# Adding up the squares of a norm in fp32 ahead of the cross-partition sum, on an eight-core Trainium2 kernel

## The chip, the cores and the metric

The kernel runs on all 8 cores of one Trainium2 chip, the same program on each with other tokens; the cores do not talk to each other. The metric is the device time in microseconds (us) of the slowest core. Before the change three runs took 2461.28, 2456.74 and 2459.48 us, median 2459.48. Engines are TensorE (PE), VectorE (DVE), ScalarE (ACT), GpSimd (POOL) and SyncE (SP, which here only issues DMAs).

## The reference

One inference step of a four-layer model with D = 1024 on context tokens and noisy latent tokens. Layers 0 and 2 are attention, layers 1 and 3 a Conformer convolution; each is followed by a squared-ReLU MLP, and every sub-layer is entered through an RMS norm with a shift and a scale.

```python
def rms_norm(x, g):
    xf = x.astype(jnp.float32)
    y = xf * lax.rsqrt(jnp.mean(xf * xf, axis=-1, keepdims=True) + RMS_EPS)
    return (y * g.astype(jnp.float32)).astype(x.dtype)

def sq_relu_mlp(h, w_up, w_down):
    return jnp.square(jax.nn.relu(h @ w_up)) @ w_down

for l in range(DEPTH):
    hp = modulate(rms_norm(xp, norm_g[l, 0]), sh1c, sc1c)
    yp = attention or conv_module(hp, ...)
    xp = xp + g1c * yp
    hp = modulate(rms_norm(xp, norm_g[l, 1]), sh2c, sc2c)
    xp = xp + g2c * sq_relu_mlp(hp, w_up[l], w_down[l])
y_prompt = rms_norm(xp, final_g)      # the same for the latent tokens xs
```

The change touches the mean of `xf * xf` over the 1024 channels.

## The kernel before

**Tiling.** A core holds 1536 tokens, feature-major: `xT` is 128 partitions x 8 chunks x 1536 tokens in fp32, `hT` the normed copy in bf16. Tokens go in three tiles t = 0, 1, 2 of 512; a chunk c of 128 channels of one tile is a 128x512 operand. Weights stream through a ring of three buffers, filled by loads that POOL issues; a piece's buffer is loaded anew when the last matmul that reads it is done (`drop_piece`).

**The order of work** is written out by `make_plan`: `p.add(engine, ...)` appends an instruction to an engine's list, and each engine runs its list strictly in order, with semaphore waits on what it needs. Two lists postpone work: `late` (an entry runs after so many calls of `tick`) and `later` (each `tick(rate)` takes up to `rate` entries).

**A norm** runs like this, for a tile: whenever a residual (`resid`, VectorE, L1425) has completed a chunk of `xT`, ScalarE squares it into one of six bf16 slots `sq` (L1225; tile 2 of attention has buffers of its own, `sq_early`, L1232). Some groups of matmuls later TensorE multiplies the squares by a 128x128 matrix of ones (`nsum`, L1038) and accumulates the 8 chunks in a PSUM bank: the sum over all channels, on every partition. Then ScalarE makes Ln and Exp of it (L1240, L1246), and 8 norm multiplications on VectorE (`nmul`, L1416), each followed by a scale and shift on ScalarE (`normed`, L1261; L1255 for the final norm), come out of the `later` list. The norm's bank is held from `norm_begin` on; the other banks take turns.

**The two places.** In the second half of the down projection (`mlp`, `hf == 1`), pieces 4 and 5 are run for all tiles, then pieces 6 and 7 tile by tile, so that tile 0's norm can finish while tile 1's products run. A group here is 16 matmuls of 128x512. At attention's output (`oprod`, groups of 8 matmuls) tile 2 is computed inside the last head pair's steps, and tiles 0 and 1 afterwards; the MLP then takes tiles in the order 2, 0, 1. The norm after a convolution also goes through `norm_begin`, and it is computed as before the change.

**POOL** issues ring loads, loads of modulation weights (`ada_load`) and of bias tables, casts keys and values, and takes a part of the convolution's layer norm (L1630, L1640). All that in one list, in order.

Of the kernel before, what the change touches and what calls it, by code (L numbers as in the profile page):

```python
# [292 lines left out]
def make_plan():  # L293
# [64 lines left out]
    def norm_begin(l, k, banks=(5, 6, 7)):  # L358
# [5 lines left out]
        return {"nid": nid, "banks": list(banks), "cnt": [0] * NT}  # L364

    def norm_chunk(ctx, c, t, source, lag=3, over=None):
        l, k = ctx["nid"]
        s = p.turn("sq")
        p.add("act", "squares", "sq", (l, k, c, t), s, source, over)
        p.n["sq_slot", s] = ("nsum", l, k, c, t)  # L370
        p.late.append([lag, lambda: norm_sum(ctx, c, t, s)])

    def norm_sum(ctx, c, t, s):
# [7 lines left out]
        p.add("pe", "products", "nsum", (l, k, c, t), s, b, n, p.freed[b] if n == 0 else None)  # L381
        if n == 7:
# [35 lines left out]
    def mlp(l, order):  # L418
# [3 lines left out]
        for hf in range(2):  # L422
# [19 lines left out]
            if hf == 1:  # L442
                ctx = norm_begin(l + 1, 0)
# [32 lines left out]
    def attention(l, arriving=None):  # L476
# [205 lines left out]
        ctx = norm_begin(l, 1)  # L682
        for fch in range(8):
# [216 lines left out]
def build_program():  # L900
# [63 lines left out]
    stg = [cut(big, 61440 + 2048 * n, 2048, F32) for n in range(4)]  # L964
    sq_early = [cut(big, 61440 + 1024 * n, 1024, BF16) for n in range(8)]
# [30 lines left out]
    def tensor_program(e, sems):  # L996
        w = Waits(e, sems)
        for job in plan.todo["pe"]:
# [32 lines left out]
            elif kind == "nsum":  # L1031
                s, b, n, freed = job[2:]
                w.wait_ge(*at[("sq",) + key])
                w.wait_ge(*at["sel",])
                if freed:
# [3 lines left out]
                         start=(n == 0), stop=(n == 7)).then_inc(sems["products"], 1)  # L1039
# [326 lines left out]
    def vector_program(e, sems):  # L1366
        w = Waits(e, sems)
        for job in plan.todo["dve"]:
# [151 lines left out]
            elif kind == "lnvar":  # L1520
# [3 lines left out]
                                       op1=ALU.subtract).then_inc(sems["ln_var"], 1)  # L1524
            elif kind == "lnsub":
# [24 lines left out]
    def pool_program(e, sems):  # L1550
        w = Waits(e, sems)
        for job in plan.todo["pool"]:
# [58 lines left out]
            elif kind == "pads":  # L1611
# [7 lines left out]
                e.memset(u5[:, :, a:z], 0.0).then_inc(sems["pads"], 1)  # L1619
            elif kind == "lnsub":  # L1620
# [167 lines left out]
```

## Time and profile before

| | |
|---|---|
| median of three runs | 2459.48 us |
| the profiled execution | 2459.26 us, span 2457.7 us on its slowest core (2443.3 to 2457.7 over the cores) |
| TensorE | 2319.0 us busy (94%) |
| VectorE | 1469.0 us (60%) |
| ScalarE | 1323.7 us (54%) |
| POOL | 278.8 us (11%) |
| mean granted TensorE clock | 0.983 on the slowest core |
| residual, L1425 | 288 x 749 ns |
| norm multiplication, L1416 | 216 x 683 ns |
| square, L1225 | 200 x 623 ns |
| normed chunk, L1261 | 192 x 803 ns |
| Ln, L1240, and Exp, L1246 | 27 x 681 ns, 27 x 602 ns |
| sum of squares, L1038 | 216 matmuls of 128x512 |

The span runs from the first to the last instruction. A matmul's own duration (379 ns) is longer than its distance to the next (about 216 ns at the full clock), since matmuls are pipelined: costs are read from distances. Where two instructions of a group stand in one row, the time is that of the run. A granted clock of 1.00 is TensorE at 2.4 GHz; 1.2 GHz is the lower level, and a mean between them says how much of a stretch was spent at each.

### The profile page before, as it was taken

The page shows a single profiled execution, that of the slowest core. Times are in us where ns is not written, and L with a number is a line of the kernel's source. Part 1 is how long each engine was busy: PE and PEld are TensorE (multiplying, and loading weights), DVE is VectorE, ACT ScalarE, POOL GpSimd, SP SyncE. Part 2 cuts the span into 40 slices and gives each one's busy share as a digit, 9 for nine tenths or more (in the row PEclk, how much of TensorE's full clock was granted, in tenths as well). Part 3 has the DMA queues.
Part 4 walks back from the last instruction along what each step waited for, and adds up shares of the span by engine and source line. Part 5 has one row for each costly group of instructions (what it writes and reads, how often), then busy time and mean ns, then how long its engine had stood idle before and what let it go on. Part 6 is the DMA issues. An engine that isn't in the chain of part 4 may idle for free.

```text
span 2457.7 us, 41660 instructions; the slowest of 8 cores (2443.3 to 2457.7 us)
## 1 busy us (share of the span) xinstructions
PE 2319.0 (94%) x14828; PEld 1094.9 (45%) x14828; DVE 1469.0 (60%) x2008; ACT 1323.7 (54%) x2106; POOL 278.8 (11%) x411
## 2 busy tenths in 40 slices
PE   2799989999999989999999998999999998999998
PEld 1344544444444534444444544444444454444443
DVE  1466766778446587769345776687853667532324
ACT  2455777657353577648244677674744446620324
POOL 2111101000001141100002110000000114000000
PEclk9899999999999989999999999999999998999999
DMA  9745716756323306596233442366641530232222
GB/s 185 167 107 126 142 36 113 129 105 110 61 44 73 65 18 107 97 147 121 48 65 110 109 103 44 69 110 105 108 71 19 98 65 18 52 52 52 52 52 103
DMA packets 74210, 212.44 MB, mean 86 GB/s; under 512 B 7436, under 2 KB 13708, under 8 KB 73880
## 3 DMA queue, kind: packets, MB, share of 16 engines
q0 software_dynamic: 49168, 169.30, 39.8%
q1 hardware_dynamic: 24840, 40.46, 4.9%
q8 instruction: 124, 2.03, 0.3%
q14 instruction: 78, 0.64, 0.1%
HBM read 332.73 MB, written 31.48 MB: 148 GB/s over the span
## 4 chain that ended last, share of the span: by engine, by line
PE 84%; DMA 5%; DVE 4%; ACT 3%; issue 3%; SPq 0%; POOL 0%; DVEq 0%; ACTq 0%; POOLq 0%
PE ps L1015 60%; PE ps L1064 12%; DMA ring<-wall 3%; PE ps L1146 3%; PE ps L1097 2%; PE ps L1125 2%; PE ps L1038 2%; PE ps L1128 2%; DVE scr L1455 2%; DMA xTs<-xT 1%; ACT hTs L1261 1%; DVE xTs L1425 1%; DMA scr<-big 1%; DVE big L1535 1%; PE ps L1182 0%
## 5 line engine op out<-in xcount | busy, mean ns | idle before, releaser
L1015 PE MATMUL ps<-hTs,ring 128*128 128x512 bf16 x4160 | 910.3, 379 | 13.4 <-ACT hTs L1261 7.6
L1015 PE MATMUL ps<-big,ring 128*128 128x512 bf16 x3072 | 678.7, 379 | 0.0
L1015 PEld LDWEIGHTS ps<-hTs,ring 128*128 128x128 bf16 x4160 | 406.4, 98 | 506.4 <-issue 21.8
L1015 PEld LDWEIGHTS ps<-big,ring 128*128 128x128 bf16 x3072 | 300.4, 98 | 361.3 <-issue 0.2
L1425 DVE SCALAR_TENSOR_TENSOR xTs<-ps,mod,xTs 128x512 f32<-128x512 f32 x288 | 213.7, 749 | 374.7 <-PE ps L1015 348.4
L1431 DVE TENSOR_TENSOR big<-big 128x512 bf16<-128x512 f32 x384 | 261.8, 690 | 173.0 <-ACT big L1270 168.0
L1270 ACT ACTIVATE big<-ps 128x512 f32<-128x512 f32 x384 | 224.1, 590 | 251.1 <-PE ps L1015 213.2
L1225 ACT ACTIVATE scr<-xTs 128x512 bf16<-128x512 f32 x200 | 121.6, 623 | 287.6 <-DVE xTs L1425 247.7
L1455 DVE SCALAR_TENSOR_TENSOR scr<-ps,vecs_s,scr 128x512 f32<-128x512 f32 (+1 forms) x320 | 194.8, 664 | 36.3 <-PE ps L1097 35.4
L1064 PE MATMUL ps<-hTs,ring 128*128 128x512 bf16 x768 | 193.8, 393 | 15.6 <-ACT hTs L1261 8.4
L1280 ACT ACTIVATE scr<-scr 128x1024 bf16<-128x1024 f32 (+1 forms) x160 | 147.2, 920 | 105.9 <-DVE scr L1455 105.9
L1215 ACT ACTIVATE ada_first<-ada_first 128x1024 f32<-128x1024 f32 x144 | 152.2, 1057 | 94.6 <-DVE ada_first L1399 73.8
L1559 POOL DMA_DIRECT2D ring<-wall x104 | 74.5, 717 | 1086.0 <-PE ps L1015 518.7
L1215 ACT ACTIVATE big<-big 128x1024 f32<-128x1024 f32 x144 | 152.2, 1057 | 76.4 <-DVE big L1399 73.4
L1399 DVE TENSOR_TENSOR ada_first<-big,scond_r 128x1024 f32<-128x1024 bf16 x144 | 175.5, 1219 | 21.9 <-DMA big<-wada 21.3
L1399 DVE TENSOR_TENSOR big<-big,scond_r 128x1024 f32<-128x1024 bf16 x144 | 175.5, 1219 | 0.0
L1416 DVE TENSOR_TENSOR scr<-xTs,ps 128x512 f32<-128x512 f32 x216 | 138.3, 683 | 47.4 <-ACT ps L1246 43.1
L1261 ACT ACTIVATE hTs<-scr,mod,coef 128x512 bf16<-128x512 f32 x192 | 141.5, 803 | 32.6 <-DVE scr L1416 32.6
L1125 PE MATMUL ps<-scr,big 128*64 128x256 bf16 (+3 forms) x1024 | 118.4, 275 | 1.9 <-ACT scr L1280 1.4
L1064 PEld LDWEIGHTS ps<-hTs,ring 128*128 128x128 bf16 x768 | 69.8, 100 | 110.4 <-issue 45.4
L1128 PE MATMUL ps<-scr,onesb 128*64 128x256 bf16 (+3 forms) x1024 | 113.8, 269 | 0.0
L1440 DVE COPY big<-ps 128x512 f32<-128x512 f32 x96 | 66.0, 687 | 74.7 <-PE ps L1064 65.0
(94 smaller groups left out, 1898.5 us busy)
## 6 DMA issues: line engine op xcount, KB each, us to landing
ring<-wall POOLq DMA_DIRECT2D x104, 1024.0 KB, 10.4
big<-wada POOLq DMA_DIRECT2D x72, 512.0 KB, 6.8
kTo<-big SPq DMA_DIRECT2D x48, 256.0 KB, 2.6
vo<-big SPq DMA_DIRECT2D x48, 256.0 KB, 2.1
scr<-tabs POOLq DMA_DIRECT2D x16, 736.0 KB, 8.6
yT<-scr SPq DMA_DIRECT2D x24, 256.0 KB, 2.1
xTs<-xT POOLq DMA_DIRECT2D x2, 2048.0 KB, 30.5
scr<-big SPq DMA_DIRECT2D x64, 54.0 KB, 7.3
```

The lines of the kernel that those rows point to most:

```text
L1015: ins = e.matmul(ps[b], lhsT=wv[:, kc, fc * fw:(fc + 1) * fw], rhs=src[:, kc, t * 512:(t + 1) * 512], start=(kc == 0), stop=(kc == nk - 1))
L1064: ins = e.matmul(ps[b], lhsT=lhsT, rhs=rhs, start=(kc == 0), stop=(kc == 7))
L1125: e.matmul(ps[b][64 * par:64 * par + 64, c0:c0 + n], lhsT=src[:, c, h * 64:(h + 1) * 64], rhs=pt[:, par, o:o + n], start=first, stop=True, ...
L1128: ins = e.matmul(ps[b][64 * par:64 * par + 64, 256 + c0:256 + c0 + n], lhsT=ones_b[:, 0:64], rhs=pt[:, par, o:o + n], start=False, stop=Tr ...
L1215: e.activation(out=ada_p[r % 2], in_=ada_p[r % 2], func=AF.Copy, accum_out=ada_acc[:, j % 2, 2 * (h % 2) + c, s_:s_ + 1]).then_inc(sems["a ...
L1261: e.activation(out=hT[:, c, t * 512:(t + 1) * 512], in_=ntmp[m % 3][:, :], func=AF.Identity, scale=coefs[l % 2][:, k, c, s_:s_ + 1], bias= ...
L1270: e.activation(out=relu_t[u % 3][:, :], in_=ps[b], func=AF.Relu).then_inc(sems["relu"], 1)
L1280: e.activation(out=pT[k % 4][:, :, 0:n], in_=zb[z % 2][:, :, 0:n], func=AF.Exp).then_inc(sems["probs"], 1)
L1399: e.tensor_tensor(out=ada_p[r % 2], in0=ada_w[h % 2][:, c, :], in1=scond_r[:, s_, :], op=ALU.mult).then_inc(sems["ada_mul"], 1)
L1425: e.scalar_tensor_tensor(out=out, in0=in0, scalar=mods[l % 2][:, g0 + fch, s_:s_ + 1], in1=out, op0=ALU.mult, op1=ALU.add).then_inc(sems[" ...
L1431: e.tensor_tensor(out=hid[:, (j % 4) * 4 + fc, t * 512:(t + 1) * 512], in0=relu_t[u % 3][:, :], in1=relu_t[u % 3][:, :], op=ALU.mult).then ...
L1455: e.scalar_tensor_tensor(out=zb[z % 2][:, :, o:o + n], in0=two[:, :, o:o + n], scalar=V("gate", 1, c * 4 + blk), in1=tab[hp % 2][:, :, o0: ...
```

## The change

`norm_begin` takes an `adder`. With `"dve"` (down projection) the squares of chunks 0 to 5 of a tile are added up in fp32 by VectorE, and the last add writes the total as bf16 into a slot of `sq`; TensorE sums that total and the squares of chunks 6 and 7: 3 matmuls instead of 8. With `"pool"` (attention's output) POOL adds chunks 0 to 6, and TensorE sums the total and chunk 7: 2 matmuls. An add is queued right behind the chunk's square; the total's `nsum` is due one tick later than a chunk's own. In the last down quarter `tick(4)` becomes `tick(2)`.

```diff
+        if ctx["adder"] and c <= 8 - ctx["total"]:
+            presum(ctx, c, t, s, lag)
+            return
         p.n["sq_slot", s] = ("nsum", l, k, c, t)
         p.late.append([lag, lambda: norm_sum(ctx, c, t, s)])
+
+    def presum(ctx, c, t, s, lag):
+        l, k = ctx["nid"]
+        first = ctx["held"][t]
+        if c == 0:
+            ctx["held"][t] = s
+            return
+        end = 8 - ctx["total"]
+        out = p.turn("sq") if c == end else None
+        p.add(ctx["adder"], "presum_" + ctx["adder"], "presum", (l, k, c, t), first if c == 1 else None, s, out)
+        for old in [s] + [first] * (c == 1):
+            if old is not None:
+                p.n["sq_slot", old] = ("presum", l, k, c, t)
+        if c == end:
+            p.n["sq_slot", out] = ("nsum", l, k, c, t)
+            p.late.append([lag + 1, lambda: norm_sum(ctx, c, t, out)])
...
-        if n == 7:
+        if n == ctx["total"] - 1:
...
-                ctx = norm_begin(l + 1, 0)
+                ctx = norm_begin(l + 1, 0, adder="dve")
...
-                    p.tick(4)
+                    p.tick(2)
...
+                    if 0 < fch < 7:
+                        p.add("pool", "presum_pool", "presum", (l, 1, fch, t), None, None, None)
...
-        ctx = norm_begin(l, 1)
-        for fch in range(8):
+        ctx = norm_begin(l, 1, adder="pool")
+        for fch in (6, 7):
             p.late.append([2, lambda fch=fch: norm_sum(ctx, fch, 2, None)])
...
+    early_sum = cut(scr, 16384, 2048, F32)
+    part_sum = {"dve": [cut(big, 49152 + 2048 * n, 2048, F32) for n in range(3)],
+                "pool": [cut(scr, 18432 + 2048 * n, 2048, F32) for n in range(2)] + [early_sum]}
...
+                w.wait_ge(*at["sq", l, k, c, t])
+                if out is not None and ("sq_slot", out - 6) in slot:
+                    w.wait_ge(*at[slot["sq_slot", out - 6]])
+                if c > 1:
+                    w.wait_ge(*at["presum", l, k, c - 1, t])
+                e.tensor_tensor(out=(total if total is not None else part)[:, :], in0=own[:, :],
+                                in1=(before if c == 1 else part)[:, :],
+                                op=ALU.add).then_inc(sems["presum_dve"], 1)
```

POOL's code for an add is the same with its own semaphore, and reads `sq_early` for tile 2.

**Place 1, attention's output of layer 0.** TensorE's list before, from the last products of tile 2 on; `ps<-big,onesb` and `ps<-scr,onesb` are sums of squares (tile 2, then tiles 0 and 1), `ps<-big,ring` the output projection, `ps<-hTs,ring` the MLP:

```order
L1064 MATMUL ps<-big,ring 128x512 x16
L1038 MATMUL ps<-big,onesb 128x512 x8
L1064 MATMUL ps<-big,ring 128x512 x16
L1038 MATMUL ps<-scr,onesb 128x512
L1064 MATMUL ps<-big,ring 128x512 x8
L1038 MATMUL ps<-scr,onesb 128x512
L1064 MATMUL ps<-big,ring 128x512 x8
```

The same place in the changed kernel:

```order
L1089 MATMUL ps<-big,ring 128x512 x16
L1063 MATMUL ps<-big,onesb 128x512 x2
L1089 MATMUL ps<-big,ring 128x512 x72
L1063 MATMUL ps<-scr,onesb 128x512 x2
L1089 MATMUL ps<-big,ring 128x512 x40
L1040 MATMUL ps<-hTs,ring 128x512 x24
L1063 MATMUL ps<-scr,onesb 128x512 x2
```

The sums that stood between groups are gone; two for each tile stand after the eleventh group and after the MLP's third, where chunk 7's stood before.

POOL's list there before (`big<-big` are casts of keys, `ring<-wall` ring loads, `big<-wada` loads of modulation weights):

```order
L1559 DMA ring<-wall 128x2x2048
L1576 CAST big<-big 128x512 x2
L1559 DMA ring<-wall 128x2x2048 x3
L1570 DMA big<-wada 128x2048 x2
L1559 DMA ring<-wall 128x2x2048 x2
```

and in the changed kernel:

```order
L1599 DMA ring<-wall 128x2x2048
L1616 CAST big<-big 128x512 x2
L1599 DMA ring<-wall 128x2x2048
L1676 TENSOR_TENSOR scr<-big 128x512
L1676 TENSOR_TENSOR scr<-big,scr 128x512 x4
L1676 TENSOR_TENSOR big<-big,scr 128x512
L1676 TENSOR_TENSOR scr<-scr 128x512 x12
L1599 DMA ring<-wall 128x2x2048 x2
L1610 DMA big<-wada 128x2048 x2
```

The 18 adds stand ahead of the two ring loads that open the MLP.

**Place 2, the second down half of layer 0.** TensorE's list before, at its beginning:

```order
L1015 MATMUL ps<-hTs,ring 128x512 x384
L1015 MATMUL ps<-big,ring 128x512 x32
L1038 MATMUL ps<-scr,onesb 128x512
L1015 MATMUL ps<-big,ring 128x512 x16
L1038 MATMUL ps<-scr,onesb 128x512
L1015 MATMUL ps<-big,ring 128x512 x16
```

and the whole half in the changed kernel:

```order
L1040 MATMUL ps<-hTs,ring 128x512 x384
L1040 MATMUL ps<-big,ring 128x512 x256
L1063 MATMUL ps<-scr,onesb 128x512 x2
L1040 MATMUL ps<-big,ring 128x512 x16
L1063 MATMUL ps<-scr,onesb 128x512
L1040 MATMUL ps<-big,ring 128x512 x48
L1063 MATMUL ps<-scr,onesb 128x512 x2
```

Sixteen groups now run without a sum, and tile 0's three come together around its last group.

ScalarE's list in the last down quarter before (`scr<-xTs` squares, `scr<-ps,vecs_s` and `ps<-scr` Ln and Exp, `hTs<-scr,mod,coef` normed chunks):

```order
L1240 ACTIVATE scr<-ps,vecs_s 128x512
L1246 ACTIVATE ps<-scr 128x512
L1261 ACTIVATE hTs<-scr,mod,coef 128x512 x4
L1225 ACTIVATE scr<-xTs 128x512
L1261 ACTIVATE hTs<-scr,mod,coef 128x512 x4
L1225 ACTIVATE scr<-xTs 128x512 x2
```

and in the changed kernel:

```order
L1265 ACTIVATE scr<-ps,vecs_s 128x512
L1271 ACTIVATE ps<-scr 128x512
L1286 ACTIVATE hTs<-scr,mod,coef 128x512 x2
L1250 ACTIVATE scr<-xTs 128x512
L1286 ACTIVATE hTs<-scr,mod,coef 128x512 x2
L1250 ACTIVATE scr<-xTs 128x512
L1286 ACTIVATE hTs<-scr,mod,coef 128x512 x2
L1250 ACTIVATE scr<-xTs 128x512
L1286 ACTIVATE hTs<-scr,mod,coef 128x512 x2
L1265 ACTIVATE scr<-ps,vecs_s 128x512
```

Two normed chunks stand ahead of each square instead of four, and the last two of tile 1 stand behind tile 2's last square and ahead of its Ln.

## Rows read from the trace of the kernel before

**Rows 1.** The page, part 4: the chain that ended last, by engine
```profile
PE 84%; DMA 5%; DVE 4%; ACT 3%; issue 3%; SPq 0%; POOL 0%; DVEq 0%; ACTq 0%; POOLq 0%
```

**Rows 2.** Windows; columns: stretch, busy us per engine, PEclk, DMA
```profile
340.00:400.00 60.00, 59.62 (x325) 27.45 (x324) 37.58 (x60) 42.96 (x69) 2.54 (x4) 1.00 0.23 43
...
865.00:945.00 80.00, 70.58 (x289) 29.77 (x288) 61.53 (x80) 60.00 (x89) 28.77 (x23) 0.93 0.25 46
```

**Rows 3.** The chain in order of time, down half and MLP: start, us, what
```profile
646.17 0.22 PE ps L1038
...
944.74 241.89 PE ps L1015 x1120
```

**Rows 4.** Timeline of TensorE, attention output, layer 0: start, us, engine, line, operation
```profile
355.59 1.89 PE L1038 MATMUL ps<-big,onesb 128*128 128x512 bf16 x8
...
372.64 1.89 PE L1064 MATMUL ps<-big,ring 128*128 128x512 bf16 x8
374.37 0.38 PE L1038 MATMUL ps<-scr,onesb 128*128 128x512 bf16 x1
...
384.30 1.89 PE L1015 MATMUL ps<-hTs,ring 128*128 128x512 bf16 x8
...
405.92 0.94 PE L1027 MATMUL ps<-scond,ring 128*128 128x2 bf16 x32
406.72 1.46 PE L1015 MATMUL ps<-hTs,ring 128*128 128x512 bf16 x6
```

**Rows 5.** Source line 1535, VectorE subtractions: duration ns min/median/max
```profile
L1535 DVE TENSOR_TENSOR big<-big x18: 673/1052/1756, 874.8 to 2080.9; 128x512 f32<-128x512 f32 x18
L1535 DVE TENSOR_TENSOR big<-big,ps x12: 679/680/689, 865.4 to 2051.3; 128x512 f32<-128x512 f32 x12
```

**Rows 6.** Groups of POOL by form: busy us, mean ns
```profile
L1576 POOL CAST big<-big 128x512 bf16<-128x512 f32 x48 | 29.3, 611 | 300.9 <-DVE big L1440 300.9
```

**Rows 7.** Source line 1630, POOL subtractions: duration ns min/median/max
```profile
L1630 POOL TENSOR_TENSOR big<-big x18: 1257/1415/1722, 867.9 to 2076.8; 128x512 f32<-128x512 f32 x18
```

**Rows 8.** Timeline of ScalarE around attention's output, layer 0
```profile
349.70 0.63 ACT L1232 ACTIVATE big<-xTs 128x512 bf16<-128x512 f32 x1 [0.33 <-DVE xTs L1425]
...
367.21 1.19 ACT L1225 ACTIVATE scr<-xTs 128x512 bf16<-128x512 f32 x2
...
383.70 0.61 ACT L1225 ACTIVATE scr<-xTs 128x512 bf16<-128x512 f32 x1
...
385.64 0.61 ACT L1225 ACTIVATE scr<-xTs 128x512 bf16<-128x512 f32 x1
```

**Rows 9.** Timeline of POOL after attention's output, layer 0
```profile
385.02 1.43 POOL L1559 DMA_DIRECT2D ring<-wall  x2 [63.78 <-PE ps L1038]
```

**Rows 10.** Source line 1559, the two ring loads of 385, then those of 1565
```profile
DMA to landing us min/median/max: 13.9/16.6/19.3
...
DMA to landing us min/median/max: 11.2/13.0/14.8
```

**Rows 11.** Timeline of ScalarE and TensorE, last down half of layer 0
```profile
699.20 1.28 ACT L1240 ACT_TABLE_LOAD   x1
...
702.83 2.94 ACT L1261 ACTIVATE hTs<-scr,mod,coef 128x512 bf16<-128x512 f32 x4 [0.95 <-DVE scr L1416]
...
705.68 0.61 ACT L1225 ACTIVATE scr<-xTs 128x512 bf16<-128x512 f32 x1
...
706.43 0.38 PE L1038 MATMUL ps<-scr,onesb 128*128 128x512 bf16 x1 [1.55 <-ACT scr L1225]
```

**Rows 12.** The chain in order of time, same half, another burst
```profile
717.82 3.45 PE ps L1015 x16
...
721.72 3.45 PE ps L1015 x16
```

**Rows 13.** Timeline of ScalarE at the very end
```profile
2446.14 0.63 ACT L1225 ACTIVATE scr<-xTs 128x512 bf16<-128x512 f32 x1 [1.88 <-DVE xTs L1425]
...
2447.39 0.69 ACT L1240 ACTIVATE scr<-ps,vecs_s 128x512 f32<-128x512 f32 x1 [0.62 <-PE ps L1038]
```

More of the change, by code:

```diff
@@ L356, in ada_piece, with norm_begin @@
             p.add("dve", "mods", "coef", (l, j // 6))
-    def norm_begin(l, k, banks=(5, 6, 7)):
+    def norm_begin(l, k, banks=(5, 6, 7), adder=None):
         p.flush()
@@ L363, in norm_begin @@
         p.held.update(b for b in banks if b is not None)
-        return {"nid": nid, "banks": list(banks), "cnt": [0] * NT}
+        return {"nid": nid, "banks": list(banks), "cnt": [0] * NT, "adder": adder,
+                "total": {None: 8, "pool": 2, "dve": 3}[adder], "held": [None] * NT}
     def norm_chunk(ctx, c, t, source, lag=3, over=None):
@@ L380, in norm_sum @@
         ctx["cnt"][t] += 1
-        p.add("pe", "products", "nsum", (l, k, c, t), s, b, n, p.freed[b] if n == 0 else None)
-        if n == 7:
+        p.add("pe", "products", "nsum", (l, k, c, t), s, b, (n, ctx["total"]), p.freed[b] if n == 0 else None)
+        if n == ctx["total"] - 1:
             m = p.turn("rstd")
@@ L1031, in tensor_program @@
             elif kind == "nsum":
-                s, b, n, freed = job[2:]
-                w.wait_ge(*at[("sq",) + key])
+                s, b, (n, total), freed = job[2:]
+                w.wait_ge(*at[("presum" if total < 8 and key[2] == 8 - total else "sq",) + key])
                 w.wait_ge(*at["sel",])
@@ L1038, in tensor_program @@
                 e.matmul(ps[b], lhsT=ones_b[:, :], rhs=squares[:, :],
-                         start=(n == 0), stop=(n == 7)).then_inc(sems["products"], 1)
+                         start=(n == 0), stop=(n == total - 1)).then_inc(sems["products"], 1)
             elif kind in ("proj", "vprod", "oprod"):
@@ L1524, in vector_program @@
                                        op1=ALU.subtract).then_inc(sems["ln_var"], 1)
+            elif kind == "presum":
+                l, k, c, t = key
+                first, s, out = job[2:]
+                part = part_sum["dve"][t]
+                own = sq[s % 6]
+                before = sq[first % 6] if first is not None else None
+                total = sq[out % 6] if out is not None else None
+                w.wait_ge(*at["sq", l, k, c, t])
[6 more added lines that the diff above has]
+                                op=ALU.add).then_inc(sems["presum_dve"], 1)
             elif kind == "lnsub":
@@ L1619, in pool_program @@
                 e.memset(u5[:, :, a:z], 0.0).then_inc(sems["pads"], 1)
+            elif kind == "presum":
+                l, k, c, t = key
+                first, s, out = job[2:]
+                part = part_sum["pool"][t]
+                if s is None:
+                    own, before, total = sq_early[c], sq_early[0], sq_early[6] if c == 6 else None
+                    w.wait_ge(*at["sq_early", l, c])
+                else:
+                    own = sq[s % 6]
+                    before = sq[first % 6] if first is not None else None
+                    total = sq[out % 6] if out is not None else None
+                    w.wait_ge(*at["sq", l, k, c, t])
+                    if out is not None and ("sq_slot", out - 6) in slot:
+                        w.wait_ge(*at[slot["sq_slot", out - 6]])
+                if c > 1:
+                    w.wait_ge(*at["presum", l, k, c - 1, t])
+                e.tensor_tensor(out=(total if total is not None else part)[:, :], in0=own[:, :],
+                                in1=(before if c == 1 else part)[:, :],
+                                op=ALU.add).then_inc(sems["presum_pool"], 1)
             elif kind == "lnsub":
```

## Prediction, made before the changed kernel ran

> **What bounds the kernel now.** I read the chain of waits by engine first: TensorE holds 84% of it [rows 1]. Next the busy time by stretch, where the change is. Around attention's output TensorE is busy 59.62 of 60 us at a granted clock of 1.00, its 2.4 GHz level [rows 2]: an instruction that leaves its queue there leaves the time, if nothing else comes late. Then the chain in order of time, for what one of the removed matmuls is worth. In the last down half a group's 16 matmuls take 3.46 us (241.89 / 1120 x 16) and the sum behind them 0.22 [rows 3]; nothing covers it. The timeline says the same at attention's output: eight early sums in a row take 1.89 us, the last of which counts with its whole 0.38, so (1.89 - 0.38) / 7 = 0.216 each [rows 4]. Last, the timelines of ScalarE, VectorE and POOL around these places, for how late their results may come. Durations of VectorE's and ScalarE's frequent instructions are in the table above.
>
> **Part 1, down projection (4 layers).** Per tile 8 sums become 3: 15 go per layer, 60 in all, at 0.2155 (the chain's 0.22 is rounded): -12.9 us. VectorE gains 5 adds per tile. An add with both inputs in SBUF took 673 ns at the least and 1756 at the most; those with a PSUM operand stayed at 679 to 689 [rows 5]. The long ones fell into a stretch where POOL added too. Here POOL only issues DMAs, so I take 0.69 and keep 1.76 as the upper end. In the first 12 groups of the half VectorE has a residual and an add per 3.46 us. In the last 12 the add waits for the square of its own chunk, and up to two norm multiplications follow: 0.75 + 0.85 (square and its hand-over) + 0.69 + 1.37 = 3.66 against TensorE's 3.46. That cycle comes three times a layer, lags 0.6 us, and five free banks (17 us) cover it. At 1.76 an add it lags 3.8, still covered. Cost 0; uncovered it would be 0.6 a layer.
>
> **Part 2, attention's output (layers 0 and 2).** Per tile 8 sums become 2: 36 x 0.216 = -7.8 us. POOL makes the adds, and it decides whether they are in time. Nearest rows: its casts of the same tile, 611 ns, and its two-input adds, 1257 to 1722 ns [rows 6, 7]. None reads bf16 in an add. I take 1.28, near the low end, since VectorE's residual and norm multiplication both have a PSUM operand here.
>
> Tile 0: TensorE ends its eleventh group at 374.37 [rows 4]. Ahead of it 12 sums are gone (6 of tile 2, 6 of tile 0) and one more moves behind, so 371.6. ScalarE, with two normed chunks and a square per 1.94 us (383.70 to 385.64), is slower here than TensorE without sums, so its squares hardly come earlier: those of chunks 5 and 6 run from 367.21 and end by 368.4 [rows 8]. POOL's last add ends near 370.4: 1.2 us in hand. Tile 1: the square of chunk 6 starts at 385.64 now, and 2.8 earlier then, with the norm of tile 0; POOL ends at 384.8. TensorE wants it at 371.6 + 0.43 + 8 x 1.728 = 385.8: 1.0 in hand. At 1722 ns, 0.2 to 0.4 is left. Waits begin from 1.94, ScalarE's pace, on. Tile 2: the square of chunk 5 starts at 349.70 and takes 0.63; two adds at even 1.72 end by 353.8, before 355.59. A slot of the squares is free one add later than it would be by its own sum, or sooner. So the cost is 0.
>
> The Trainium skill, "GPSIMD Engine Reference", § 4.1 Engine selection, speaks against this move: elementwise adds belong on VectorE, as GPSIMD is about twice as slow with two inputs; § 8 Key points adds that it shares its SBUF interfaces with VectorE and contends with instructions that have two SBUF inputs. By that rule the adds would take the long end of their rows and the sum would lose nothing yet, as 0.2 us is left there; the trace agrees with both statements [rows 5, 7].
>
> **What is queued behind POOL's adds.** Two ring loads and two loads of modulation weights. The ring loads issue at 385.02 [rows 9], 0.7 after the last output group (384.30) [rows 4]; then they issue at 384.9 while that group ends at 380.6, so 3.6 us later against TensorE's work. Layer 0 lands its two in 13.9 and 19.3 us, beside 1 MB of conditioning rows on SP's queue; layer 2, without these, in 11.2 and 14.8 [rows 10]. TensorE wants the second at 406.72 now, and at 380.6 + 20.7 (twelve groups) + 0.43 + 0.8 = 402.6 then. It lands between 384.9 + 0.7 + 14.8 = 400.4 and 404.9. SP's load will start 4 us ahead of it, which speaks for the low end: a wait of 0 to 2.3, I take 0.5, in layer 0 alone. Layer 2 wants its load 20 us on and has it after 15.
>
> **Part 3, a pace of 2 in place of 4.** In layer 0 a table load, Ln, Exp and four normed chunks stand ahead of a square on ScalarE (699.20, 702.83, 705.68), and TensorE's sum waits 1.55 us for it, to 706.43 [rows 11]. With two chunks ahead the square comes 1.4 sooner, but TensorE arrives 0.4 sooner: about 0.5 stays, -1.0. Without the table load the burst costs less: a step of 3.90 us (717.82 to 721.72) where a group and its sum make 3.67 [rows 12]. There are six such excesses in the four down halves, 0.14 to 0.43 us, 1.5 together; I count -1.5, at the other end 0.
>
> The price is at the very end. Two of tile 1's last normed chunks now stand between tile 2's last square and its Ln. The square runs 2446.14 to 2446.77 and Ln starts at 2447.39 [rows 13]; two chunks take 1.5, so Ln starts at 2448.3: +0.9. At the other layers' ends the same slip is covered: eight groups (13.8 us) stand before tile 2 is wanted, and its chain is 0.75 + 0.63 + 0.4 + 0.7 + 0.6 + 0.7 + 8 x 0.8 = 10.2 us, 11.1 with the slip. If that cover failed, it would be 0.9 a layer.
>
> **Sum.** -12.9 - 7.8 + 0.5 - 1.0 - 1.5 + 0.9 = -21.8 us. The profiled execution took 2459.26 (span 2457.7); the median of the runs is 2459.48, 0.2 away, so the change carries over: 2437.5, I say 2437 us.
>
> **Rivals.**
> (a) A part is given back. POOL's adds with bf16 inputs run at 2.4 us. Then the last two of tile 0 end at 368 + 2 x 2.4 plus 1 of backlog, 373.8 against 371.6, and tile 1 likewise: four tiles x 2.2 = 9, so 2446. For it: no such operands in the trace. Against: casts at 0.61, adds well under 1.94.
> (b) The clock moves. It was 0.93 between 865 and 945 [rows 2]: 14% of that stretch, 11 us, at the 1.2 GHz level, after waits of TensorE. Over the span the mean of 0.983 makes 84 us at that level. Everything behind 355 starts 4 to 20 us earlier; if such spells change by a tenth, that is 8 us at half speed, 4 us either way: 2433 to 2441, inside the forecast.
> (c) No change: TensorE only follows another bound. For it: the ring loads issue when TensorE is done, and ScalarE is busy 43 of 60 us [rows 2]. Against: 1120 matmuls without a wait follow the conv layer's norm, and 59.62 of 60 us are TensorE's. 2459.
> (d) Slower: POOL's adds make TensorE wait longer than it saves. From tile 0's square of chunk 2 (near 361.8, three of ScalarE's periods ahead of 367.8) five adds follow. To lose 22 us each of four tiles must wait 5.5: 361.8 + 5p = 371.6 + 5.5, p = 3.1 us. It decides from there; at 4 us an add the four waits are 10 each: 2459 - 22 + 40 = 2477. Nothing on POOL is near that for 512 elements.
>
> **Chances.** The forecast with (b) inside it 0.80, (a) 0.13, (c) 0.04, (d) 0.03. A measurement of this kernel tells about 0.2%, 4.9 us, from no change; (a) is still faster by that, and a little of it may fall below. Faster 0.94, same 0.03, slower 0.03. The range: all waits of part 3 gone, no ring wait and a kind clock make -23 - 6 = 2430; the other end is (a), 2446, and I give 2430 to 2447.
>
> **What would show each step.** 120 sum matmuls where there were 216. Steps of 3.46 through the last down half. Layer 0's MLP starting at 380.6. POOL's adds at 1.25 to 1.45, the last of a tile ending before TensorE's pair of sums. A wait of 0 to 2.3 us for a ring load near 402. The wait of 1.55 down to 0.5. Ln of the last tile 2.2 us after its square starts, now 1.25. Wrong would be: TensorE waiting for POOL ahead of a sum, POOL's adds over 1.94 us, VectorE's over 1 us, or 8 us more than now at the 1.2 GHz level.

## The result, and the profile after

The changed kernel takes 2438.44 us, the kernel before beside it 2460.38: a ratio of 0.9909, 95% interval 0.9887 to 0.9931. That is 21.9 us less; the forecast was 21.8 less, 2437. In some executions, whatever the kernel, the cores of one die run at a lower granted clock and take longer (2691.43 of the changed kernel, 2712.7 of the one before): medians of whole times below count them, ratios and intervals do not, and the last four kernels, all so on cores 4 to 7, are compared on cores 0 to 3 and without the runs in which these were so too. Over its other three runs the changed kernel's median is 2435.82 and the kernel's before 2459.48, 23.7 apart, while the single runs lie between 2433.98 and 2441.05, and between 2456.74 and 2461.28. A difference of 2 us in the whole is therefore not resolved.

The page of the changed kernel, its span, part 1's first line and part 4's engines:

```profile
span 2432.1 us, 41653 instructions; the slowest of 8 cores (2420.1 to 2432.1 us)
PE 2295.1 (94%) x14732; PEld 1085.3 (45%) x14732; DVE 1510.1 (62%) x2068; ACT 1322.8 (54%) x2106; POOL 320.2 (13%) x447
...
PE 84%; DMA 5%; DVE 4%; issue 3%; ACT 3%; SPq 0%; POOL 0%; DVEq 0%; ACTq 0%; POOLq 0%
```

TensorE is busy 23.9 us less (2319.0 before) and keeps the 84% of the chain that it had [rows 1]. The gain is TensorE's own time. Which step brought how much is read from stretches of TensorE's timeline, since most of these repeat from core to core to 0.02 us (layer 3's, which runs to the end of the span, to 0.3, and layer 1's in the kernel before to 0.1), while the whole moves by some us with start-up and with spells at the lower clock.

Attention's output of layer 0 in the changed kernel, TensorE's timeline (start, us, engine, line, operation):

```profile
353.85 0.59 PE L1063 MATMUL ps<-big,onesb 128*128 128x512 bf16 x2
354.28 15.70 PE L1089 MATMUL ps<-big,ring 128*128 128x512 bf16 x72
369.82 0.59 PE L1063 MATMUL ps<-scr,onesb 128*128 128x512 bf16 x2
370.25 8.80 PE L1089 MATMUL ps<-big,ring 128*128 128x512 bf16 x40
378.88 5.34 PE L1040 MATMUL ps<-hTs,ring 128*128 128x512 bf16 x24
384.06 0.59 PE L1063 MATMUL ps<-scr,onesb 128*128 128x512 bf16 x2
384.50 15.87 PE L1040 MATMUL ps<-hTs,ring 128*128 128x512 bf16 x72
400.20 0.94 PE L1052 MATMUL ps<-scond,ring 128*128 128x2 bf16 x32
401.00 1.24 PE L1040 MATMUL ps<-hTs,ring 128*128 128x512 bf16 x5
```

Before, eight sums opened the stretch and the MLP began 28.71 us behind their start (355.59, 384.30 [rows 4]); now two open it and the MLP begins 25.03 us behind (353.85, 378.88). That is 3.67 less, 17 x 0.216; the eighteenth removed sum fell inside the MLP. No row shows an idle time before a sum: POOL is in time. Its timeline:

```profile
365.91 2.47 POOL L1676 TENSOR_TENSOR scr<-scr 128x512 f32<-128x512 bf16 x2 [0.47 <-ACT scr L1250]
...
381.88 1.16 POOL L1676 TENSOR_TENSOR scr<-scr 128x512 bf16<-128x512 bf16 x1 [0.76 <-ACT scr L1250]
382.98 1.45 POOL L1599 DMA_DIRECT2D ring<-wall  x2
```

Tile 0's last add (the second of the pair) ends at 368.38, TensorE wants it at 369.82. Tile 1's ends at 383.04 against 384.06. The ring loads stand right behind; the second, issued at 383.7, lands within 15.7 us, by 399.4, and the weights wanted at 401.00 cost no wait.

The last down half of layer 0, TensorE's timeline from the last group of tile 0 on:

```profile
684.97 0.59 PE L1063 MATMUL ps<-scr,onesb 128*128 128x512 bf16 x2
685.40 3.62 PE L1040 MATMUL ps<-big,ring 128*128 128x512 bf16 x16
688.86 0.38 PE L1063 MATMUL ps<-scr,onesb 128*128 128x512 bf16 x1
689.07 10.52 PE L1040 MATMUL ps<-big,ring 128*128 128x512 bf16 x48
699.43 0.38 PE L1063 MATMUL ps<-scr,onesb 128*128 128x512 bf16 x1
700.15 0.38 PE L1063 MATMUL ps<-scr,onesb 128*128 128x512 bf16 x1 [0.34 <-ACT scr L1250]
```

Three groups now run in 10.4 us without a sum between. One wait is left, 0.34 where there was 1.55 [rows 11].

### The profile page after: what moved, and what is told of

Its sections match the earlier page's. It is cut to its first block, busy times and chain, and to the rows that moved or that the text cites. A ratio compares the mean times of both kernels' runs of the same rounds, so it can differ in the third digit from the quotient of the medians.

```text
span 2432.1 us, 41653 instructions; the slowest of 8 cores (2420.1 to 2432.1 us)
## 1 busy us (share of the span) xinstructions
PE 2295.1 (94%) x14732; PEld 1085.3 (45%) x14732; DVE 1510.1 (62%) x2068; ACT 1322.8 (54%) x2106; POOL 320.2 (13%) x447
## 4 chain that ended last, share of the span: by engine, by line
PE 84%; DMA 5%; DVE 4%; issue 3%; ACT 3%; SPq 0%; POOL 0%; DVEq 0%; ACTq 0%; POOLq 0%
PE ps L1040 62%; PE ps L1089 12%; DMA ring<-wall 3%; PE ps L1171 2%; PE ps L1122 2%; PE ps L1150 2%; PE ps L1153 2%; DVE scr L1480 2%; DMA xTs<-xT 1%; DVE big L1575 1%; PE ps L1063 1%; DVE xTs L1450 1%; ACT hTs L1286 1%; DMA scr<-big 1%; PE ps L1207 0%
## 5 line engine op out<-in xcount | busy, mean ns | idle before, releaser
L1040 PE MATMUL ps<-big,ring 128*128 128x512 bf16 x3072 | 667.0, 379 | 0.0
```

Source lines behind the costliest of these rows:

```text
L1040: ins = e.matmul(ps[b], lhsT=wv[:, kc, fc * fw:(fc + 1) * fw], rhs=src[:, kc, t * 512:(t + 1) * 512], start=(kc == 0), stop=(kc == nk - 1))
```

## The experiments

All stretches here are in us, worked out from TensorE's timeline: the median over the cores. "Output" runs from the start of tile 2's early sums to the MLP's first matmul, in layers 0 and 2. "Down l" runs from the first product of layer l's second down half to the next layer's first product; layer 3's runs to the end of the span. In the last row "down 0" to "down 2" mean something else than above it, see "Further in the same direction".

| kernel | output 0 | output 2 | down 0 | down 1 | down 2 | down 3, end |
|---|---|---|---|---|---|---|
| before | 28.71 | 28.71 | 89.77 | 88.78 | 88.41 | 100.65 |
| changed | 25.04 | 25.03 | 85.11 | 84.60 | 84.61 | 97.54 |
| down part alone | 28.70 | 28.71 | 85.11 | 84.61 | 84.61 | 97.52 |
| attention part alone | 25.04 | 25.04 | 89.76 | 88.69 | 88.62 | 100.34 |
| adds made, all sums kept | 28.71 | 28.71 | 88.19 | 87.85 | 87.85 | 101.51 |
| changed, pace of 4 | 25.04 | 25.04 | 89.95 | 88.50 | 88.49 | 98.33 |
| before, pace of 2 | 28.70 | 28.71 | 88.13 | 87.84 | 87.84 | 100.98 |
| POOL's adds twice | 29.67 | 29.72 | 85.11 | 84.61 | 84.61 | 97.52 |
| attention's adds on VectorE | 32.96 | 33.38 | 85.10 | 84.60 | 84.61 | 97.53 |
| 2 sums in the down half | 25.03 | 25.03 | 84.10 | 83.74 | 83.74 | 97.40 |

**The two parts apart.** The down part alone: `norm_begin(l, 1)` with all eight early sums, no adds by POOL.

```diff
-        ctx = norm_begin(l, 1, adder="pool")
-        for fch in (6, 7):
+        ctx = norm_begin(l, 1)
+        for fch in range(8):
```

> The down part alone: VectorE's adds and the pace of 2, attention's output as before. Theory (a removed sum is worth its 0.216 us of TensorE, adds are free): layer 0's second down half and last quarter 4.7 us shorter, layer 2's 3.8, the whole about 14.5 us less than before, 2446; the stretch from layer 0's last products to its MLP as before. Rival (most of the gain comes from attention's output, or from spells of the clock): down halves shorter by under 2 us each, whole 2455.

Measured: 2444.68 us, ratio 0.9943 (0.9927 to 0.996). The forecast was 2446. The down halves are as in the changed kernel to 0.02 us, the outputs as before.

The attention part alone:

```diff
-                ctx = norm_begin(l + 1, 0, adder="dve")
+                ctx = norm_begin(l + 1, 0)
...
-                    p.tick(2)
+                    p.tick(4)
```

> POOL's adds at attention's output alone, down projection as before with its pace of 4. Theory: each of the two output stages 3.9 us shorter, 7.8 in all, 2452.5; down halves as before to 0.1 us. Rival (POOL's adds disturb VectorE or delay the ring loads of the MLP): 4 us or less in all, 2456, with a wait for the ring in layer 0.

Measured: 2453.47, ratio 0.9978 (0.9968 to 0.9989), outputs shorter by 3.67. The parts do not disturb each other: 0.0057 and 0.0022 add up to 0.0079, beside 0.0091 for both, within the intervals. The whole of this kernel lost 5.2 where its two stages lost 7.8; the rest lies in stretches that the edit leaves alone, and which one took it isn't shown.

**Do the adds cost anything?** All adds are made, none is used; slots are held for both readers (`total` is 8 here, and `adds` holds the old numbers).

```diff
-        if ctx["adder"] and c <= 8 - ctx["total"]:
+        if ctx["adder"] and c <= 8 - ctx["adds"]:
             presum(ctx, c, t, s, lag)
-            return
...
-        end = 8 - ctx["total"]
-        out = p.turn("sq") if c == end else None
+        out = None
```

> All adds of the changed kernel are made but not used; TensorE sums all eight squares of a tile as before; the pace of 2 stays. Theory: adds cost nothing, so this stands at the kernel before less what the pace gives (about 2 us): 2457.5, with steps of 3.67 us in the down halves and 216 sum matmuls. Rival (adds take time on the path: slots held longer, VectorE late with residuals): 2463 or more, with waits of TensorE for residuals or squares.

Measured: 2457.22, ratio 0.9991 (0.9982 to 1.0001). It has to be held against the kernel before with the pace of 2:

```diff
-                    p.tick(4)
+                    p.tick(2)
```

> The kernel before with the last down quarter's pace of 2 and nothing else. Theory (the pace is worth only the waits that the bursts caused): layer 0's down half 1.6 us shorter, layer 2's 0.6, as with adds made but unused, and the very end up to 0.9 longer: 2457.5. Together with the pace-4 kernel, whose down halves gained nothing, this says that adds and pace gain 4.7 a layer only together. Rival (the pace is the gain, the sums are not): down halves shorter by 3 us or more, 2448.

Measured: 2455.11, ratio 0.998 (0.9958 to 1.0002). The adds cost 0.06 us in layer 0's down half (88.19 against 88.13), 0.01 in the other two, and 0 at attention's output. At the very end they cost 0.5 (101.51 against 100.98). The pace alone is worth 1.64 in layer 0, 0.94 in layer 1 and 0.57 in layer 2, and costs 0.33 at the end. The wholes alone would not tell: both intervals reach 1. From there, the removed sums give 3.02, 3.24, 3.23 and 3.44. Fifteen at 0.216 are 3.24; layer 0 of the changed kernel has the wait of 0.34, where the kernel before with the pace of 2 shows none, and at the end the last sum waits 1.30 for its square and not 1.51. The rival that the pace is the gain is out, and so, but for the 0.5 at the end, is the one that the adds take time.

**The pace of 4 with the adds.** The changed kernel, with the old pace back in the last down quarter:

```diff
-                    p.tick(2)
+                    p.tick(4)
```

> The changed kernel with the last down quarter's pace of 4 instead of 2. Theory: TensorE's wait behind the table load in layer 0 comes back to about 1.5 us (0.34 in the changed kernel), small excesses of 0.1 to 0.4 in the others, and the very end is 0.6 us shorter, so 1 to 2 us more than the changed kernel: 2440. Rival (with five sums less per tile the burst has room enough): the same as the changed kernel within 0.5 us at these places, or 0.6 less.

Measured: 2451.72 us, ratio 0.9968 (0.9954 to 0.9982), 13 above the changed kernel and not 1 to 2. Layer 0's down half takes 89.95, longer than the 89.77 before, with 15 sums fewer in it; layers 1 and 2 are at their old times too, without a table load: on core 0, layer 1 has two waits, of 1.74 and 1.69. The last half with the end is still 2.3 us shorter (98.33 against 100.65). TensorE in layer 0's half, core 5:

```profile
699.53 0.38 PE L1063 MATMUL ps<-scr,onesb 128*128 128x512 bf16 x1
703.09 0.38 PE L1063 MATMUL ps<-scr,onesb 128*128 128x512 bf16 x1 [3.18 <-ACT scr L1250]
703.31 1.02 PE L1040 MATMUL ps<-big,ring 128*128 128x512 bf16 x4
...
719.42 0.38 PE L1063 MATMUL ps<-scr,onesb 128*128 128x512 bf16 x1 [1.71 <-ACT scr L1250]
```

A sum stands idle for 3.18 us, and one of tile 2 for 1.71, waiting for a square of ScalarE. With the 0.34 of the changed kernel taken off, that is 4.55 of the 4.84 lost. VectorE (residual, add, norm multiplications) and ScalarE (normed chunks, squares) in the same stretch:

```profile
693.62 2.48 DVE L1441 TENSOR_TENSOR scr<-xTs,ps 128x512 f32<-128x512 f32 x4 [2.07 <-ACT ps L1271]
696.02 0.74 DVE L1450 SCALAR_TENSOR_TENSOR xTs<-ps,mod,xTs 128x512 f32<-128x512 f32 x1
697.25 0.61 ACT L1250 ACTIVATE scr<-xTs 128x512 bf16<-128x512 f32 x1
698.10 0.69 DVE L1562 TENSOR_TENSOR scr<-scr,big 128x512 bf16<-128x512 bf16 x1 [1.34 <-ACT scr L1250]
698.71 2.48 DVE L1441 TENSOR_TENSOR scr<-xTs,ps 128x512 f32<-128x512 f32 x4
699.49 2.94 ACT L1286 ACTIVATE hTs<-scr,mod,coef 128x512 bf16<-128x512 f32 x4 [1.62 <-DVE scr L1441]
701.10 1.41 DVE L1450 SCALAR_TENSOR_TENSOR xTs<-ps,mod,xTs 128x512 f32<-128x512 f32 x2
702.33 1.14 ACT L1250 ACTIVATE scr<-xTs 128x512 bf16<-128x512 f32 x2
```

The first residual is already late: its group ended at 692.6, but VectorE stood 2.07 us for the norm's Exp and then made four multiplications, so it starts at 696.02. Its square waits for ScalarE to 697.25, the add waits for that square to 698.10, four multiplications follow to 701.2, and only then comes the next residual, at 701.10: a cycle of 5.08 us, where TensorE makes a group in 3.46. Two squares then stand back to back, 702.33 to 703.47, behind four normed chunks; the idle sum wants the first of them. Meanwhile TensorE needs the square of a chunk two groups after its product, whatever number of banks is free. With two multiplications in the cycle it is 3.57 (the changed kernel's residuals of the last layer: 2412.58, 2416.15), 0.11 behind TensorE's group each time and not 1.6. In one table, layer 0's down half:

| | all sums | 3 sums |
|---|---|---|
| pace of 4 | 89.77 | 89.95 |
| pace of 2 | 88.13 or, with the adds, 88.19 | 85.11 |

In layer 0 the adds need the pace of 2; without it the gain of 15 sums is given back whole, and 0.18 more.

On three of the eight cores it is more than the median: layer 0's half takes 91.34, 92.84 and 91.59 us on cores 1, 2 and 3, and 89.90 to 89.97 on the others. All have the same wait, 3.16 to 3.18. On core 2 TensorE runs at the 1.2 GHz level behind it (a granted clock of 0.50), and on core 5 it stays at 1.00 from 703 to 708:

```profile
695.50:701.00 5.50, 5.50 (x14) 1.91 (x13) 0.00 (x0) 0.00 (x0) 0.00 (x0) 0.50 0.00 0
```

So a wait can cost more than its own length, here up to 2.9 us more, and it does so on some cores only.

**How much room POOL has.** Each of its adds is made twice, first into a spare buffer:

```diff
+                e.tensor_tensor(out=(part_sum["pool"][0] if s is None else spare)[:, :], in0=own[:, :], in1=before[:, :],
+                                op=ALU.add).then_inc(sems["pool_dummy"], 1)
```

> The changed kernel with each of POOL's adds made twice, the first into a spare buffer: an add's pace is 2.33 us (2 x 1.165) against ScalarE's 1.93 per square. Theory: TensorE waits about 1.9 us ahead of tile 0's pair of sums and 1.2 ahead of tile 1's, so each output stage is 3 us longer than in the changed kernel, 2444.5 in all. Rival 1 (there is more room than read): under 1 us a stage. Rival 2 (waits pile up through the slots or the ring loads behind): 6 us a stage or more.

Measured: 2448.99, ratio 0.9948 (0.9922 to 0.9975); outputs 4.63 and 4.69 longer than in the changed kernel, where 3 was forecast. POOL's last two instructions of tile 0 and TensorE's pairs of sums behind tiles 0 and 1, slowest core:

```profile
371.49 1.16 POOL L1677 TENSOR_TENSOR scr<-scr 128x512 f32<-128x512 bf16 x1
372.79 1.16 POOL L1696 TENSOR_TENSOR scr<-scr 128x512 bf16<-128x512 bf16 x1
374.09 0.59 PE L1068 MATMUL ps<-scr,onesb 128*128 128x512 bf16 x2 [2.79 <-POOL scr L1696]
...
390.33 0.59 PE L1068 MATMUL ps<-scr,onesb 128*128 128x512 bf16 x2 [1.84 <-POOL scr L1696]
```

The waits are 2.79 and 1.84, not 1.9 and 1.2. The distance from one POOL add to the next is 1.30 (371.49 to 372.79), not the 1.165 of its own duration, so a pair takes 2.6. Taken with 2.6, tile 0's four backlogged pairs give 1.1 more, beside the 0.9 measured. At 2.6 us an add, above ScalarE's 1.93 per square, each tile waits (tile 2 for 0.24); at 1.30 none does. Nothing between the two was run.

The 4.63 is not the sum of these two waits, though it looks so. Tile 1's pair stands behind the MLP's first product and so outside of the stretch; on this core the output takes 27.98, which is 2.94 longer. On six of the eight cores it takes 29.7 in layer 0: the same 2.79, and then 1.7 us in which TensorE ran at the 1.2 GHz level. Core 2, behind its sum at 373.50:

```profile
375.00:377.00 2.00, 2.00 (x6) 0.73 (x5) 1.26 (x2) 1.04 (x2) 1.86 (x2) 0.50 0.00 0
```

There tile 1's wait is 0.9 to 1.1, as TensorE comes later. Up to tile 1's sums, layer 0 takes 4.7 to 5.7 us more than in the changed kernel, layer 2 5.7 to 5.9, below the 6 of rival 2.

**The other engine for the same adds.** Attention's adds go to VectorE's list:

```diff
-                        p.add("pool", "presum_pool", "presum", (l, 1, fch, t), None, None, None)
+                        p.add("dve", "presum_dve", "presum", (l, 1, fch, t), None, None, None)
...
-        ctx = norm_begin(l, 1, adder="pool")
+        ctx = norm_begin(l, 1, adder="att")
```

> The changed kernel with attention's adds on VectorE instead of POOL. Theory: where norm multiplications run beside them VectorE needs 0.75 + 0.85 + 0.69 + 1.37 = 3.66 us per 1.73 us group, so it falls behind by more than the five free banks hold; each output stage is 8 to 15 us longer than with POOL, the whole 2455 to 2468, with waits of TensorE for residuals. Rival (VectorE's add of 0.69 fits, POOL's is 1.16): the same as the changed kernel or faster.

Measured: 2472.62, ratio 1.0054 (1.0031 to 1.0078): slower than before the change, and above the 2468 that was the most expected. The MLP begins 7.9 and 8.4 us later than with POOL, and the last sum of tile 1 comes 13.5 later in both layers. VectorE's cycle and TensorE's waits:

```profile
368.49 0.74 DVE L1450 SCALAR_TENSOR_TENSOR xTs<-ps,mod,xTs 128x512 f32<-128x512 f32 x1
370.27 0.69 DVE L1566 TENSOR_TENSOR scr<-scr 128x512 f32<-128x512 bf16 x1 [1.05 <-ACT scr L1250]
370.88 1.28 DVE L1441 TENSOR_TENSOR scr<-xTs,ps 128x512 f32<-128x512 f32 x2
372.08 0.74 DVE L1450 SCALAR_TENSOR_TENSOR xTs<-ps,mod,xTs 128x512 f32<-128x512 f32 x1
...
372.97 1.89 PE L1089 MATMUL ps<-big,ring 128*128 128x512 bf16 x8 [0.68 <-DVE xTs L1450]
375.90 1.89 PE L1089 MATMUL ps<-big,ring 128*128 128x512 bf16 x8 [1.05 <-DVE scr L1441]
380.61 0.38 PE L1063 MATMUL ps<-scr,onesb 128*128 128x512 bf16 x1 [2.81 <-DVE scr L1566]
...
401.85 0.58 PE L1063 MATMUL ps<-scr,onesb 128*128 128x512 bf16 x1 [3.93 <-DVE scr L1566]
```

From residual to residual it is 3.59 us (368.49, 372.08), of which 1.05 is spent waiting for the square; a group of TensorE takes 1.73 here. TensorE stands 2.81 ahead of tile 0's sums, 3.93 ahead of tile 1's, and 0.68 and 1.05 ahead of two output groups, behind VectorE as well. VectorE's add is shorter (0.69 against 1.16), and it is the wrong engine here all the same, since it is the one whose residuals free the banks and start the squares.

**Further in the same direction.** VectorE adds chunks 0 to 6, TensorE makes 2 sums per tile; POOL's writes of zeros ahead of a convolution wait for the last add, which reads the same memory.

```diff
-                "total": {None: 8, "pool": 2, "dve": 3}[adder], "held": [None] * NT}
+                "total": {None: 8, "pool": 2, "dve": 2}[adder], "held": [None] * NT}
```

> The changed kernel with VectorE adding chunks 0 to 6 in the down half too, so that TensorE makes 2 sums per tile instead of 3. Theory by the sum: 12 sums less, 2.6 us: 2435.8. Rival (chunk 6's add and its wait for the square run into the norm multiplications of the tile before, as at the pace of 4): the down halves 1 us longer or more, 2441.

Measured: 2432.69 us, ratio 0.9879 (0.9827 to 0.9931): 5.8 below the changed kernel's median, though the intervals overlap. The table seems to say 1.01, 0.86, 0.87 and 0.14, together 2.9. But that is read across a moved border. With three sums per tile, one sum of tile 2 stands behind the next layer's first group; with two, both do, and they bring a wait of their own. TensorE in layer 0, core 5:

```profile
690.60 0.59 PE L1063 MATMUL ps<-scr,onesb 128*128 128x512 bf16 x2
691.03 13.98 PE L1040 MATMUL ps<-big,ring 128*128 128x512 bf16 x64
704.84 0.38 PE L1063 MATMUL ps<-scr,onesb 128*128 128x512 bf16 x1
705.41 0.38 PE L1063 MATMUL ps<-scr,onesb 128*128 128x512 bf16 x1 [0.19 <-ACT scr L1250]
...
717.71 0.38 PE L1063 MATMUL ps<-scr,onesb 128*128 128x512 bf16 x1
718.79 0.38 PE L1063 MATMUL ps<-scr,onesb 128*128 128x512 bf16 x1 [0.70 <-ACT scr L1250]
```

The wait behind the table load is 0.19 and not 0.34, but the last sum waits 0.70 where it waited for nothing. Read up to the end of tile 2's sums, median over the cores, layers 0, 1 and 2 take 87.12, 86.51 and 86.51 us, and 87.05, 86.55 and 86.55 in the changed kernel. The fourth sum in each of these gains of the table only moved behind its border, and what the other three save (0.65) is eaten by waits there, all of it in layer 0 and all but 0.04 in layers 1 and 2. With the 0.14 at the end, 0.2 us can be ascribed, not the 2.6 of the forecast; layer 2's MLP, whose instructions are the same, is 0.28 shorter besides. Whether the rest of the whole's difference is real stays open. For the kernel before and the changed one with either pace the border is harmless: each has one group and one sum behind it, 1.94 us.

**The last four kernels.** They ran beside the kernel before (2553.94 there), and what is compared is of cores 0 to 3. For each run the median of these cores' spans is taken, and of these the median over the runs: 2449.5 us for the kernel before.

> The changed kernel itself once more, to stand beside the others on one chip: 2438.4 within 2 us, each down half and each output stage as in its first profile to 0.1 us; what differs from core to core and run to run lies in the convolution layers and before attention's output.

Measured: outputs 25.03 and 25.03, down 85.11, 84.60, 84.61, end 97.64. Every touched stretch repeats to 0.1 us. The spans' median is 2427.8, 21.7 below the kernel before; the whole of all cores, 2534.01, tells nothing beside 2438.4.

> The version with two sums per tile in the down half, once more on the same chip as the changed kernel: 2.6 to 3.9 us faster than it (12 sums at 0.216, plus what is left of the wait in layer 0).

Measured: 2531.47 in all; down 84.10, 83.75, 83.75, end 97.39. Up to the end of tile 2's sums it is 87.12, 86.51 and 86.52 against 87.06, 86.55 and 86.55, so the stretches repeat, and with the end 0.3 us can be ascribed. The spans' median is 2425.6, 2.2 below its neighbour, with ranges that overlap (2423.9 to 2429.3 and 2423.3 to 2433.0). The forecast of 2.6 to 3.9 isn't shown.

```diff
-                    p.tick(2)
+                    p.tick(4 if l == DEPTH - 1 else 2)
```

> Two sums per tile in the down half, and the pace of 4 in the last layer only, to have the very end shorter. Theory from the pace-4 kernel: the last half loses some 1.5 to 3 us in waits for squares and the end gains 0.6, so 1 to 2 us slower than with the pace of 2 throughout: 2434. Rival (the tail counts more): 0.6 faster, 2432.

Measured: 2525.43 in all; its end takes 98.12 against 97.39 with the pace of 2. That is 0.73 slower where the edit is, less than the 1 to 2 of the theory but of its sign, and the rival is out. The spans' median is 2426.8.

```diff
-        ctx = norm_begin(l, 1, banks=(None, None, None))
+        ctx = norm_begin(l, 1, banks=(None, None, None), adder="pool")
```

> The changed kernel with POOL's adds for the norm behind each convolution as well: 36 sums fewer. Theory (a removed sum is worth 0.216 us only where TensorE is the bound): TensorE is busy 70.6 of the 80 us there and waits for VectorE, ScalarE and, in between, at 1.2 GHz, and POOL has subtractions of the layer norm in the same list, so the stretch gains under 2 us a layer or loses some: 2434 to 2442. Rival (the removed sums pay there too): 3.9 a layer, 2430.6.

Measured: 2577.2 in all, above its three neighbours and above the kernel before. The spans' median is 2465.3 over four runs (single cores 2456.2 to 2471.4), where the changed kernel's is 2427.8: 37 us longer, at a mean granted clock of 0.976 and not 0.983. Both the theory (2434 to 2442) and the rival (faster by 3.9 a layer) missed: POOL's adds behind a convolution don't pay, they lose more than the whole change gains. Which wait does it is not shown. The profiled execution took 5232.81 us, with TensorE's matmuls at a mean of 720 to 725 ns where they took 379, so that no stretch of it can be read.

**The stretches beside the whole.** The touched stretches of the changed kernel are shorter by 3.97 (output 0, read up to the MLP's second piece, 406.72 - 355.59 before and 401.00 - 353.85 now, 3.98), 3.88 (output 2, with the sum inside the MLP), 4.66, 4.18, 3.80 and 3.11: 23.6 us. The medians of all runs moved 21.9, those over three runs each 23.7. The stretches between, with the same instructions in both kernels, differ by -7.5 to +3.0 us when a core is compared with itself; in the convolution of layer 1 and the MLP behind it the median core is 1.4 longer. The slowest core there, the same 80 us of work as in [rows 2]:

```profile
854.60:934.60 80.00, 71.80 (x288) 30.35 (x288) 61.68 (x81) 59.55 (x88) 28.77 (x23) 0.92 0.22 44
```

The granted clock, behind POOL's column, is 0.92 where it was 0.93. Spells at the lower clock could make up such differences, but no kernel was run that holds them still, and a gap of 2 us between stretches and whole is within what single runs scatter. Nothing has to be missing.

## Why the prediction was right, and where a step missed

That the whole came out at 21.9 less where 21.8 was forecast is luck to this precision: the stretches give 23.6. Term by term, the sums of the down halves were forecast as 12.9 and gave 12.9, attention's output 7.8 and 7.85, the ring load's wait +0.5 and nothing, the pace -1.6 net and -2.8. The mechanism, sums leaving a TensorE that has no slack, is what the runs show; the size of the pace and the reason why it matters are what it had wrong.

**Part 1, the sums.** 0.2155 each, 3.23 per layer for 15; measured 3.24 and 3.23 in layers 1 and 2, 3.02 and 3.44 in layers 0 and 3, 12.93 in all. Right. The adds: VectorE's duration was forecast as 0.69.

```profile
L1562 DVE TENSOR_TENSOR big<-scr,big x36: 691/693/694, 655.9 to 2410.0; 128x512 f32<-128x512 bf16 x36
```

It took 691 to 694 ns, with bf16 and fp32 mixed. The cost of 0 is right for the pace of 2 only (0.06 in layer 0, 0.01 in layers 1 and 2, and 0.5 at the very end in the kernel that keeps all sums, which the forecast did not have), and the cover named for it, "five free banks (17 us)", is the wrong one; it was to hold a lag of 3.8 at 1.76 us an add too. What limits is that a sum wants its square two groups on, 6.9 us, in which a cycle longer than TensorE's group may lag only once or twice. At the pace of 4 a residual started 3.4 us behind its group and the next cycle added 1.6: 5 us, far within the banks' 17, and TensorE stood still for 3.18. By the same working part 1 would have been given back in part at 1.76 an add; no kernel with such adds was run.

**Part 2, POOL.** 7.8 forecast, 7.85 measured. The margins were forecast as 1.2 and 1.0 and are 1.4 and 1.0. The add was put at 1.28:

```profile
L1676 POOL TENSOR_TENSOR scr<-scr x24: 1152/1164/1172, 355.7 to 1549.1; 128x512 f32<-128x512 bf16 x20, 128x512 bf16<-128x512 bf16 x4
```

With bf16 inputs it takes 1.16, shorter than any of the fp32 ones [rows 7]; its distance to the next is 1.30. The rule of the Trainium skill, "GPSIMD Engine Reference", § 4.1 Engine selection, by which VectorE is the place for an elementwise add, holds for one add alone (0.69 against 1.16); placed by it, the kernel was slower than before. What decided was which engine's list had room, and the trace disagrees with the rule here as advice.

**Behind POOL's adds.** The ring loads issue at 382.98 against a last output group that ends at 378.88, 4.1 late where 4.3 was worked out (384.9 against 380.6; the "3.6" beside them took off the 0.7 that they were late before). The wait of 0.5 was not there: the load landed by 399.4, 15.7 us from its issue and not 19.3, and was wanted at 401.00.

**Part 3, the pace.** Here the term was mis-sized, with both errors on the same side: -1.0 - 1.5 + 0.9 = -1.6 was forecast, and the pace alone gives -3.15 + 0.33 = -2.8. The waits of the bursts were put at 1.0 + 1.5 = 2.5; the pace alone gives 1.64 + 0.94 + 0.57 = 3.15 in the first three layers. The wait behind the table load, of which "about 0.5 stays", came out at 0.34. The price at the end was forecast as 0.9; without adds it is 0.33 net of what the pace saves there. The end itself reads:

```profile
2419.89 0.63 ACT L1250 ACTIVATE scr<-xTs 128x512 bf16<-128x512 f32 x1 [0.92 <-DVE xTs L1450]
2420.54 1.33 ACT L1280 ACTIVATE scr<-scr,vecs_s 128x512 f32<-128x512 f32 x2
2421.78 0.67 ACT L1265 ACTIVATE scr<-ps,vecs_s 128x512 f32<-128x512 f32 x1
```

Ln starts 1.89 us after its square starts, before 1.25 [rows 13]: 0.64 later. The two chunks ahead of it are the final norm's, 1.33 us for two and not 1.51. And the meaning of the term was missed: the pace was treated as an edit with a price of its own, added to the others. It is what makes part 1 possible, worth 4.8 us in layer 0 and about 13 us in all once the adds are there.

**Rivals.** (a) did not come, but its mechanism did when POOL was slowed to 2.6 us an add. (b), the clock: the whole stayed inside the range, and spells at 1.2 GHz behind waits were seen in two of the kernels. (c) is out, since the stretches are shorter by what the sums took. (d) did not come with POOL; with the adds in VectorE's list it did, TensorE waiting longer than it saves.

## What to carry to other kernels

Work moved off a saturated engine is worth its time there only if the engine that takes it has room in its list at that moment: compare the cycle of everything it does per period with the bound engine's period, waits for its own inputs included, and compare how late its result may come with the nearest consumer, not with the largest buffer. Here, in layer 0's down half, one edit alone lost 0.2 us, the other alone gained 1.6, and both together gained 4.7, so two edits of one change are tested as a 2 x 2 table. When the whole moves by more than the effect, compare stretches between fixed instructions: where no spell at the lower clock falls in them they repeat to some hundredths of a us. Put the border of a stretch behind everything that the edit can move: a "gain" of 0.9 to 1.0 us a layer here was work and a wait that had gone behind it.

## What the runs showed of the hardware

- POOL's add of 128x512 takes 1.14 to 1.17 us with bf16 in one or both inputs (the changed kernel), and a subtraction 1.26 to 1.72 with fp32 in both; back to back the distance is 1.30. In the kernel with each add made twice, on the slowest core, two of them ran beside VectorE's squaring of hidden tiles, whose two inputs are in SBUF (at 386.05, three in 4.69 us): POOL's took 1.43 and 1.42, VectorE's 1.56 each.
- VectorE's add of the same size takes 0.69 us with bf16 in both inputs or mixed with fp32, and with its output either (60 adds of the changed kernel, POOL not adding beside them).
- After a wait of about 3 us TensorE fell to the 1.2 GHz level on some cores and not on others: behind 3.16 to 3.18 us, in the changed kernel with the pace of 4, on three of eight (a granted clock of 0.50 on core 2, 1.00 on core 5), behind 2.79 on six of eight in layer 0 of the kernel with each of POOL's adds made twice (1.7 us lost; a granted clock of 0.50 on core 2, 1.00 throughout on core 0).
- A sum matmul costs 0.216 us of a stretch where nothing else waits: 17 of them made 3.67 in both layers' outputs, and in the down halves with the pace of 2 the 15 of a layer made 3.02 to 3.44.
